# Weight splits at other places, square sums by array quarter, and early gate products on other banks in a fused encoder layer

## The chip, the cores and the metric

The kernel runs as one program on the eight cores of one Trainium2 chip. Every core computes the output of its own tokens, and no core talks to another. The metric is the device time of the slowest core in microseconds (us).

A core has five engines with a queue of their own each, worked off in order: TensorE (PE; its weight loads are PEld), VectorE (DVE), ScalarE (ACT), GpSimd (POOL) and SyncE (SP), which here issues the transfers. Engines wait for one another by semaphores. Matrix products write to PSUM, eight banks of 128 x 512 float32 values.

## The reference

One layer of a bidirectional encoder, for a sample of 1024 tokens and a prompt of 512, with 1024 channels; cut to its steps:

```python
mod = silu(c) @ w_ada + b_ada             # shift1, scale1, gate1, shift2, scale2, gate2
h = rmsnorm(x) * (1 + scale1) + shift1
u, q, k, v = split(h @ w_in)              # 512 columns each
f_out = fourier_mix(u, w_fmix)            # real part of a 2-D DFT, then a linear map per group
a_out = neighbourhood_attention(rms(q), rms(k), v, rpb)   # windows of 8 x 16 on the token grid
x = x + gate1 * (concat(rms(f_out), rms(a_out)) @ w_o)
h2 = rmsnorm(x) * (1 + scale2) + shift2
y = x + gate2 * ((silu(h2 @ w_gate) * (h2 @ w_up)) @ w_down)   # 2816 inner channels
```

## The kernel before

A core owns 8 columns of the token grid: 192 tokens (`OWN`), 128 of the sample and 64 of the prompt; its keys are those of 24 columns (`KEYS`, 576). Channels lie on the 128 partitions, tokens along the free dimension, so a matrix product has a 128 x 128 weight block as the stationary operand.

**Precision.** Values are float32; products run in `fp32r`, three per block: weight hi by data hi, hi by lo, lo by hi. A weight unit is 128 x 1024 values (8 blocks), 90 in all: 0 to 3 keys, 4 to 11 values and queries in turn, 12 to 15 Fourier (`UU`), 16 to 23 the projection `w_o` (`UO`), 24 to 67 gate and up in turn (`UG`), then `w_down` (`UD`). Each unit is loaded by SyncE (`load_w`, which waits until the unit that had the slot is used up), then split: ScalarE writes the rounded `w_hi` (`hi_w`, L488) and VectorE the rest `w_lo` (`lo_w`, L738; for units 31, 35, 39, ... GpSimd, L481). Where in the engines' queues a split stands is written by hand: `hi_until(n)` and `lo_until(n)` issue all splits below n that have not been issued yet. `tile_product` multiplies one block: hi by both halves of the data (L1135) and lo by the hi half (L1137, L1134).

**Order.** A DFT over the tokens and the conditioning `w_ada` come first, then keys; four rounds of values (L1194) and queries; then the attention in steps `s` = 0 to 14, in which `scores`, `turn_p` (transpose), `attend`, the Fourier products `fourier_u` (L1239) and `fourier_map`, the last conditioning units (`ADA_TURN`) and the first half of the projection (`OUT_AT`) are woven together. In each step ScalarE takes an exponential (L638), copies `pt` and `mix` (L648 to L662), and splits the unit that `SPLIT_AT` gives for the step; VectorE does that unit's low half a step later. In step 11 ScalarE copies `mrow` (L521) for `turn_mod(2)` (L1040), and in step 12 it takes the first root for the norm of the concatenation (`root_mix`); the second follows after the loop, and then come the four `mix_hl` copies of the attention half (L629).

**Conditioning products** (`ada_unit`, L1032) have 32 rows of output each, so four of them stand side by side in the quarters of the array, on 512 columns.

**Keys and values.** A key tile's root (`root_k`, L557, semaphore `k_rooted`) is the last reader of the two banks that held the tile. The values accumulate over four rounds in banks 0, 1, 2, 3 and 5, one per tile of 128 tokens; those banks held key tiles 1 and 2 before.

**Projection and second norm.** `out_mix(o, half)` makes channel tile o in bank `O_BANK[o]`. For each o ScalarE copies one half (`o_tmp`), VectorE adds the other, scales by the norm and the gate (L960 to L973) and gets `x1`, kept in `own` (`x1_ready`, two per tile); ScalarE writes the high half of row o of `h2` and the square `sqx`, VectorE the low half (`lo_h2`, L953, `h2_ready`). The sum of squares over channels is eight products with a matrix of ones, one for each o (`x1_sums`, L1340), into bank `X1_SUM`; ScalarE's root of it (`x1_rooted`, L701) and a reciprocal give the scale `r2`, which is applied after the gate and up products, so these do not wait for it.

**Gate and up.** `gate_up(j, i, ks)` multiplies blocks `ks` of tile j (i = 0 gate, 1 up) in bank `G_BANK[j % 4] + i`. Tile 0 goes row by row as `h2` gets ready; between its rows stand blocks of tile 1 (`SECOND_AT`), which wait for `x1_ready` 14 as their banks held projection tiles 4 and 6. From tile 2 on a tile runs whole, 16 block products; tile 3 waits for `x1_rooted`, tile j > 3 for `gu_added` of tile j - 4. In the loop over tiles ScalarE splits two units, then copies half of the sums (`gu_tmp`, L707); VectorE splits, adds (L999), scales by `r2` (L1006), multiplies (L990) and takes the low half (L983). Then `w_down` runs over 8 output tiles.

What the diff moves in the splits, by unit (the units of a projection tile o stand behind its `x1`):

| unit | ScalarE before | VectorE before |
|---|---|---|
| 21, 22, 23 | steps 9, 10, 11 | steps 10, 11, 12 |
| 24 | step 13 | step 14 |
| 25 | behind the four `mix_hl` copies | tile 1 |
| 26, 27, 28 | tiles 4, 6, 7 | tiles 4, 6, 7 |

## Time and profile before

| | |
|---|---|
| three timed runs, us | 373.95, 374.70, 375.02 (median 374.7) |
| the profiled execution, us | 374.15 |
| spans of cores 0 to 7, us | 370.0, 371.7, 369.4, 370.9, 370.7, 372.0, 369.5, 371.4 |
| mean granted TensorE clock | 0.999 on core 0, 0.995 on core 5, 1.000 on the others |
| busy on core 5 (share of its span) | PE 351.8 us (95%), PEld 84%, DVE 70%, ACT 57%, POOL 16% |
| DMA | 84.62 MB, mean 227 GB/s |

A span reaches from the first to the last instruction of a core; the time of an execution is longer than its slowest span, here by 2.15 us. Busy time of TensorE is modelled from matmuls that overlap, so the start of one matmul to the start of the next is the safer measure. In a row of the timeline the first number is the start, the second the length of the group, x the number of instructions, and the bracket the idle time of the engine before it, with what ended it. The clock is a share of 2.4 GHz.

### The profile page before, as it was taken

Reading aid. Unit: us, or ns where it says so; the run is one execution under the profiler, and the core shown is the slowest. Engines: PE = TensorE matmul, PEld = TensorE weight load, DVE = VectorE, ACT = ScalarE, POOL = GpSimd, SP = SyncE. Lnnn points to the kernel's source line nnn. Section 1 sums busy time; section 2 is a strip of 40 time slices with the busy share of each in tenths; the row PEclk is TensorE's granted clock in tenths of the full one; section 3 lists DMA queues with packets and bytes.
Section 4 is the critical chain, followed back from the end, with each engine's and each line's share of the span. In section 5 each row is a group of like instructions: output and inputs, shape, how many; then the busy total and the mean of one; then the engine's idle time right before and its main releaser. Section 6 shows DMA issues by size and latency. Waiting matters only on the chain.

```text
span 372.0 us, 6130 instructions; the slowest of 8 cores (369.4 to 372.0 us)
## 1 busy us (share of the span) xinstructions
PE 351.8 (95%) x2396; PEld 313.7 (84%) x2396; DVE 261.8 (70%) x466; ACT 210.7 (57%) x402; POOL 60.4 (16%) x52
## 2 busy tenths in 40 slices
PE   0899997999999999999989999999999999999996
PEld 0897577788777777767679989999999999999996
DVE  1893119526897735945455999999999999697812
ACT  4792239732813338564775579677777776576200
POOL 0000000296206700000000003523222220000000
PEclk9999999999999999999989999999999999999999
DMA  7999996993698779996951856977867868739200
GB/s 182 334 340 345 344 310 212 288 312 112 181 320 299 203 203 264 256 302 181 273 181 58 240 214 194 310 234 229 226 224 235 222 225 236 227 131 318 103 12 21
DMA packets 21052, 84.62 MB, mean 227 GB/s; under 512 B 2448, under 2 KB 4128, under 8 KB 17824
## 3 DMA queue, kind: packets, MB, share of 16 engines
q1 hardware_dynamic: 20688, 81.98, 71.2%
q0 software_dynamic: 336, 2.26, 2.0%
q8 instruction: 19, 0.31, 0.4%
q14 instruction: 9, 0.07, 0.1%
HBM read 83.44 MB, written 0.79 MB: 226 GB/s over the span
## 4 chain that ended last, share of the span: by engine, by line
PE 77%; DMA 9%; SPq 4%; DVE 4%; ACT 4%; issue 2%; DVEq 0%; ACTq 0%
PE bank L1135 31%; PE bank L1137 13%; DMA ada<-in_w_ada 7%; PE bank L1127 7%; PE bank L1194 6%; PE bank L1032 5%; PE bank L1239 4%; PE bank L1082 3%; DMA w_raw<-in_weights 2%; SPq L381 2%; PE bank L1134 2%; ACT m L541 1%; SPq L389 1%; DVE w_lo L738 1%; PE bank L1109 1%
## 5 line engine op out<-in xcount | busy, mean ns | idle before, releaser
L738 DVE TENSOR_TENSOR w_lo<-w_raw,w_hi 128x1024 fp32r<-128x1024 f32 x80 | 97.3, 1243 | 26.5 <-ACT w_hi L488 26.5
L1135 PE MATMUL bank<-h,w_hi 128*128 128x388 f32 (+1 forms) x384 | 111.5, 362 | 0.6 <-DVE w_lo L738 0.4
L488 ACT ACTIVATE w_hi<-w_raw 128x1024 fp32r<-128x1024 f32 x90 | 91.1, 1049 | 10.9 <-DMA w_raw<-in_weights 10.9
L1137 PE MATMUL bank<-h,w_lo 128*128 128x194 f32 (+1 forms) x336 | 84.6, 252 | 0.0
L1135 PEld LDWEIGHTS bank<-h,w_hi 128*128 128x128 f32 x384 | 69.2, 189 | 2.0 <-issue 0.8
L1137 PEld LDWEIGHTS bank<-h,w_lo 128*128 128x128 f32 x336 | 64.1, 191 | 0.0
L481 POOL TENSOR_TENSOR w_lo<-w_raw,w_hi 128x1024 fp32r<-128x1024 f32 x10 | 26.4, 2639 | 151.7 <-ACT w_hi L488 151.7
L1135 PE MATMUL bank<-act_hl,w_hi 128*128 128x384 f32 x176 | 50.0, 358 | 0.0
L1137 PE MATMUL bank<-act_hl,w_lo 128*128 128x192 f32 x168 | 42.1, 250 | 0.0
L1135 PEld LDWEIGHTS bank<-act_hl,w_hi 128*128 128x128 f32 x176 | 32.5, 188 | 0.0
L1137 PEld LDWEIGHTS bank<-act_hl,w_lo 128*128 128x128 f32 x168 | 32.1, 191 | 0.0
L1059 PE MATMUL bank<-ts_hi,x_hi 128*128 128x256 f32 x64 | 18.2, 306 | 10.2 <-DVE ts_hi L783 10.2
L458 POOL TENSOR_SCALAR hf<-hf,coef 128x256 f32<-128x256 f32 (+1 forms) x16 | 15.4, 979 | 70.8 <-DVE hf L355 70.8
L1032 PE MATMUL bank<-ada,silu_pad 128*32 128x512 f32 x192 | 25.4, 604 | 0.7 <-DMA ada<-in_w_ada 0.7
L990 DVE SCALAR_TENSOR_TENSOR a<-gu,sg 128x128 f32<-128x128 f32 (+1 forms) x44 | 24.7, 602 | 0.2 <-ACT sg L713 0.2
L1127 PE MATMUL bank<-h,w_hi 128*128 128x288 f32 x128 | 22.8, 300 | 1.4 <-DVE h L824 1.4
L707 ACT ACTIVATE gu_tmp<-bank 128x388 f32<-128x388 f32 x22 | 10.9, 495 | 22.0 <-PE bank L1135 22.0
L1059 PEld LDWEIGHTS bank<-ts_hi,x_hi 128*128 128x128 f32 x64 | 12.5, 208 | 12.1 <-DVE ts_hi L783 10.2
L1127 PEld LDWEIGHTS bank<-h,w_hi 128*128 128x128 f32 x128 | 18.7, 189 | 4.3 <-issue 4.0
L1194 PE MATMUL bank<-w_hi,h 128*128 128x512 f32 x64 | 20.1, 395 | 0.4 <-issue 0.4
L1135 PE MATMUL bank<-mix_hl,w_hi 128*128 128x384 f32 x64 | 19.7, 375 | 0.0
L1006 DVE TENSOR_TENSOR gu<-gu,r 128x384 f32<-128x384 f32 x22 | 17.7, 804 | 0.8
(171 smaller groups left out, 631.6 us busy)
## 6 DMA issues: line engine op xcount, KB each, us to landing
w_raw<-in_weights SPq DMA_DIRECT2D x90, 512.0 KB, 5.5
ada<-in_w_ada SPq DMA_DIRECT2D x24, 1024.0 KB, 9.1
x_raw<-in_x_tok SPq DMA_DIRECT2D x12, 512.0 KB, 12.5
nb_s<-in_bias_s POOLq DMA_DIRECT2D x1, 1536.0 KB, 10.4
...
```

The costliest lines, as they stand in the source:

```text
L458: pool.tensor_scalar(hf[:, k, :, c], hf[:, k, :, c], scalar_of(coef1, k, r), None, ALU.mult).then_inc(hf_scaled, 1)
L481: pool.tensor_tensor(w_lo[s][:], w_raw[s][:], w_hi[s][:].bitcast(F32), ALU.subtract).then_inc(w_ready["pool"], 1)
L488: act.activation(w_hi[s][:], w_raw[s][:], ACT.Copy).then_inc(w_hi_ready, 1)
L738: dve.tensor_tensor(w_lo[s][:], w_raw[s][:], w_hi[s][:].bitcast(F32), ALU.subtract).then_inc(w_ready["dve"], 1)
L990: dve.scalar_tensor_tensor(a32[:, j % 2, c], gu[:, j % 2, 1, c], gu[:, j % 2, 1, OWN + r:OWN + r + 1], sg[:, j % 2, c], ALU.add, ALU.mult) ...
L1006: dve.tensor_tensor(products, products, r2[:].unsqueeze(1).broadcast_to([128, 2, OWN]), ALU.mult).then_inc(gu_scaled, 1)
L1032: last = pe.matmul(bank[PAD * q:PAD * q + PAD, ADA_BANK[g]], silu_pad[:, k], ada[a][:, 512 * q:512 * q + 512], start=k == 0, stop=k == KT - 1)
L1059: last = pe.matmul(bank[:, k // 2, 256 * (k % 2):256 * (k % 2) + 256], x[X_BUF[t]][:, 128 * k:128 * k + 128], table[:, t], start=t == 0 an ...
L1127: last = pe.matmul(bank[:, K_BANK[j] + c, 0:KC], a[:, k], h[:, k, i, KC * c:KC * c + KC], start=k == 0 and a is hi and i == 0, stop=k == K ...
L1135: last = pe.matmul(out[:, 0:2 * n], w[0], both, start=start, stop=stop)
L1137: last = pe.matmul(out[:, 0:n], w[1], hi, start=False, stop=False)
L1194: last = pe.matmul(out, h[:, 2 * i + k, a, c], b[:, k], start=first and e == 0, stop=end and e == 2)
```

## The change

- `SPLIT_AT`: units 21, 22 and 23 are split at steps 10, 12 and 13, and no unit 24 in the loop. ScalarE splits units 24 and 25 between the second root and the `mix_hl` copies, and 26 to 29 behind tiles 0, 1, 4 and 6 of the projection (`HI_O`). VectorE splits unit 24 ahead of the projection's tiles and 25 to 28 behind tiles 0, 2, 4 and 6 (`LO_O`).
- The sum of squares: the squares of four channel tiles go to the four quarters of the array at a time, `x1_sums(0)` behind row 4 of the gates and `x1_sums(1)` behind the last early block. ScalarE copies the result (`x1_copied`), and one product with the matrix of ones, in the middle of gate tile 2, adds the quarters; the 32 equal rows of a quarter are divided out in the root's scale.
- Early blocks of tile 1: `G_BANK` gives tile 1 banks 0 and 1, and `GATE_AT` and `UP_AT` place four gate blocks behind row 3 already, without the wait for `x1_ready` 14. `X1_SUM` moves to bank 7; `D_BANK` follows `G_BANK`.
- Values: the first two token tiles wait for `k_rooted` 2 only, the wait for 3 stands before the third.
- `mods`: one addition for the four that made a third of `mod`. `turn_mod(1)` stands ahead of the last query sums.

```diff
--- before.py
+++ after.py
@@ -277,6 +277,7 @@
         mix_ready = sem("fourier_ready"), sem("attention_ready")
         o_half, o_added, o_scaled, x1_ready, x1_squared, x1_summed, x1_rooted, x1_rstd = (
             sem(n) for n in ("o_half", "o_added", "o_scaled", "x1_ready", "x1_squared", "x1_summed", "x1_rooted", "x1_rstd"))
+        x1_copied = sem("x1_copied")
         shift_hi_ready, shift_ready, h2_hi_ready, h2_ready = (
             sem(n) for n in ("shift_hi_ready", "shift_ready", "h2_hi_ready", "h2_ready"))
         gu_halved, gu_added, gu_scaled, gu_silu, act_mul, act_hi_ready, act_ready = (
@@ -298,9 +299,9 @@
         V_BANK = (0, 1, 2, 3, 5)
         S_BANK, T_BANK, U_BANK, AV_BANK, F_BANK = (0, 1), (2, 3), 5, 6, 4
         MIX_SUM = F_BANK, U_BANK
-        O_BANK, X1_SUM = (0, 1, 2, 3, 7, 4, 6, 5), 0
-        G_BANK = (2, 6, 4, 0)
-        D_BANK = (4, 5, 0, 1, 2, 3, 6, 7)
+        O_BANK, X1_SUM = (0, 1, 2, 3, 7, 4, 6, 5), 7
+        G_BANK = (2, 0, 4, 6)
+        D_BANK = (4, 5, 6, 7, 2, 3, 0, 1)
 
 
         ADA_STEP = {UK + j: ADA_GROUP + j for j in range(FT)} | {UV[j]: ADA_GROUP + FT + j for j in range(FT)}
@@ -355,7 +356,8 @@
                     eng.tensor_copy(out, part).then_inc(done, 1)
 
 
-        SPLIT_O = {1: 26, 4: 27, 6: 28, 7: 29}
+        HI_O = {0: 26, 1: 27, 4: 28, 6: 29}
+        LO_O = {0: 25, 2: 26, 4: 27, 6: 28}
 
         DOWN_LATE, DOWN_AFTER = FF - 1, 36
         DOWN_TILES = [t for t in range(KT * FF) if t != DOWN_LATE]
@@ -367,10 +369,10 @@
         U_AT = {2 * g + half: (g, half) for g in range(FT) for half in range(2)}
         F_AT = {2 * g + 3: g for g in range(FT)}
         ADA_TURN = {1: 16, 2: 17, 3: 18, 4: 19, 5: 20, 7: 21, 8: 22, 10: 23}
-        SPLIT_AT = {1: 15, 2: 16, 3: 17, 4: 18, 6: 19, 8: 20, 9: 21, 10: 22, 11: 23, 13: 24}
+        SPLIT_AT = {1: 15, 2: 16, 3: 17, 4: 18, 6: 19, 8: 20, 10: 21, 12: 22, 13: 23}
         OUT_AT = {12: 0, 13: 1, 14: 2}
         AHEAD = 7
-        SECOND_AT = {5: (0, 1, 2), 6: (3, 4, 5), 7: (6, 7)}
+        GATE_AT, UP_AT = {3: range(4), 5: (4, 5), 6: (6,), 7: (7,)}, {3: (), 5: range(4), 6: (4, 5, 6), 7: (7,)}
         A_SUM_AT = {10: (0, 1), 12: (2,)}
 
         with nc.Block() as block:
@@ -669,9 +671,9 @@
                     if s in SPLIT_AT:
                         hi_until(SPLIT_AT[s] + 1)
                 root_mix(1)
+                hi_until(26)
                 for i in range(FT):
                     hi_attention_mix(i)
-                hi_until(26)
 
                 def square_x1(o):
                     act.wait_ge(x1_ready, 2 * o + 2)
@@ -692,13 +694,15 @@
                     if o:
                         hi_h2(o - 1)
                         square_x1(o - 1)
-                    if o in SPLIT_O:
-                        hi_until(SPLIT_O[o])
+                    if o in HI_O:
+                        hi_until(HI_O[o] + 1)
                 hi_h2(KT - 1)
                 square_x1(KT - 1)
                 hi_until(split_until(UG + 1))
-                act.wait_ge(x1_summed, KT)
-                act.activation(r2[:], bank[:, X1_SUM, 0:OWN], ACT.Sqrt, scale=1.0 / D, bias=eps_t[:]).then_inc(x1_rooted, 1)
+                act.wait_ge(x1_summed, 2)
+                act.activation(sqx[:, 0], bank[:, X1_SUM, 0:OWN], ACT.Copy).then_inc(x1_copied, 1)
+                act.wait_ge(x1_summed, 3)
+                act.activation(r2[:], bank[:, X1_SUM, OWN:2 * OWN], ACT.Sqrt, scale=1.0 / (PAD * D), bias=eps_t[:]).then_inc(x1_rooted, 1)
 
                 def ff_halves(j):
                     act.wait_ge(w_used, UG + 2 * j + 2)
@@ -793,12 +797,11 @@
                 def mods(g):
 
                     dve.wait_ge(mod_turned, g + 1)
-                    for q in range(4):
-                        a = 2 * KT * g + FT * q
-                        dve.tensor_tensor(mod[:, a:a + FT],
-                                          bank[:, ADA_BANK[g], 0:32].rearrange("p (i g r) -> p i g r", g=4, r=2)[:, :, q],
-                                          vec[:, V_BADA + a:V_BADA + a + FT].unsqueeze(2).broadcast_to([128, FT, 2]), ALU.add
-                                          ).then_inc(mod_ready, 1)
+                    a = slice(2 * KT * g, 2 * KT * g + 2 * KT)
+                    bias = vec[:, V_BADA + a.start:V_BADA + a.stop].rearrange("p (q i) -> p i q", i=FT)
+                    dve.tensor_tensor(mod[:, a].rearrange("p (q i) r -> p i q r", i=FT),
+                                      bank[:, ADA_BANK[g], 0:32].rearrange("p (i q r) -> p i q r", q=4, r=2),
+                                      bias.unsqueeze(3).broadcast_to([128, FT, 4, 2]), ALU.add).then_inc(mod_ready, 4)
 
                 def coefs(out, m, gain, count):
                     dve.wait_ge(mod_ready, 4 * count)
@@ -953,6 +956,7 @@
                     dve.scalar_tensor_tensor(h2[:, k, 1, c], own[:, k, c], scalar_of(coef2, k, r), h2[:, k, 0, c].bitcast(F32),
                                              ALU.mult, ALU.subtract).then_inc(h2_ready, 1)
 
+                lo_until(25)
                 dve.wait_ge(own_in, 16)
                 for o in range(KT):
                     i = o % 2
@@ -972,8 +976,8 @@
                     for r, c in PARTS:
                         dve.scalar_tensor_tensor(own[:, o, c], o_sum[:, i, c], mod_of(GATE1, o, r), own[:, o, c], ALU.mult, ALU.add
                                                  ).then_inc(x1_ready, 1)
-                    if o in SPLIT_O:
-                        lo_until(SPLIT_O[o])
+                    if o in LO_O:
+                        lo_until(LO_O[o] + 1)
                 lo_h2(KT - 1, 0)
                 lo_h2(KT - 1, 1)
 
@@ -1173,6 +1177,8 @@
                     for k in range(2):
                         for m in range(5):
                             if i == 0 and k == 0 and m == 0:
+                                pe.wait_ge(k_rooted, 2)
+                            if i == 0 and k == 0 and m == 2:
                                 pe.wait_ge(k_rooted, FT - 1)
                                 pe.wait_ge(hf_dve, 3)
                             if i == 0 and k == 1 and m == 0:
@@ -1309,8 +1315,8 @@
                     if s + 1 < STEPS and s % 3 == 1:
                         scores(s + 1)
                     if s == 0:
+                        turn_mod(1)
                         query_sums(FT - 1)
-                        turn_mod(1)
                     if 0 <= s - 2 < STEPS:
                         turn_p(s - 2)
                     if 0 <= s - 3 < STEPS and (s - 3) % 3:
@@ -1335,9 +1341,13 @@
                         out_mix(OUT_AT[s], 0)
 
 
-                def x1_sums(o):
-                    pe.wait_ge(x1_squared, o + 1)
-                    pe.matmul(bank[:, X1_SUM, 0:OWN], ones_all[:], sqx[:, o], start=o == 0, stop=o == KT - 1).then_inc(x1_summed, 1)
+                def x1_sums(half):
+
+                    pe.wait_ge(x1_squared, 4 * half + 4)
+                    for q in range(4):
+                        last = pe.matmul(bank[PAD * q:PAD * q + PAD, X1_SUM, 0:OWN], ones_all[:, 0:PAD], sqx[:, 4 * half + q],
+                                         start=half == 0, stop=half == 1)
+                    last.then_inc(x1_summed, 1)
 
                 mix_sums(1, a_squared, (FT - 1,))
                 pe.wait_ge(pt_ready, STEPS)
@@ -1350,10 +1360,6 @@
                     if o >= AHEAD:
                         out_mix(o, 0)
                     out_mix(o, 1)
-                    if o == KT - 3:
-                        x1_sums(0)
-                x1_sums(1)
-                x1_sums(2)
 
 
                 def gate_up(j, i, ks):
@@ -1365,12 +1371,13 @@
                     pe.wait_ge(h2_ready, 2 * k + 2)
                     for i in range(2):
                         gate_up(0, i, (k,))
-                    if k >= 3:
-                        x1_sums(k)
-                    for m in SECOND_AT.get(k, ()):
-                        pe.wait_ge(x1_ready, 2 * 7)
-                        for i in range(2):
-                            gate_up(1, i, (m,))
+                    if k == 4:
+                        x1_sums(0)
+                    if k in GATE_AT:
+                        for i, blocks in enumerate((GATE_AT[k], UP_AT[k])):
+                            for m in blocks:
+                                gate_up(1, i, (m,))
+                x1_sums(1)
                 for j in range(2, FF):
                     if j < 3:
                         pe.wait_ge(x1_ready, 2 * KT)
@@ -1380,6 +1387,10 @@
                         pe.wait_ge(gu_added, j - 3)
                     for i in range(2):
                         gate_up(j, i, range(KT))
+                        if (j, i) == (2, 0):
+                            pe.wait_ge(x1_copied, 1)
+                            pe.matmul(bank[:, X1_SUM, OWN:2 * OWN], ones_all[:], sqx[:, 0], start=True, stop=True
+                                      ).then_inc(x1_summed, 1)
 
 
                 for t in DOWN_TILES:
```

## Rows read from the trace of the kernel before

**Rows 1.** Spans and mean granted TensorE clock of the cores.

```profile
core 1: 371.7 us, clock 1.000
...
core 5: 372.0 us, clock 0.995
```

**Rows 2.** Busy time by stage, core 5 (PE, PEld, DVE, ACT, POOL; clock, DMA).

```profile
226.00:319.00 93.00, 93.00 (x646) 93.00 (x645) 90.65 (x133) 65.66 (x121) 25.47 (x10) 1.00 0.79 240
191.60:195.00 3.40, 3.40 (x21) 2.69 (x21) 2.21 (x7) 1.26 (x3) 0.00 (x0) 0.52 0.02 6
```

**Rows 3.** Start of the values: chain of core 5, timeline of core 1.

```profile
99.69 0.42 issue
...
100.65 0.77 ACT L557 ACTIVATE rk<-bank,eps_t 128x576 f32<-128x576 f32 x1
...
101.51 0.70 PE L1194 MATMUL bank<-w_hi,h 128*128 128x512 f32 x2 [1.10 <-DVE w_lo L738]
```

**Rows 4.** Timeline of the attention tail, core 5: VectorE, ScalarE, TensorE.

```profile
182.88 0.55 DVE L910 CUSTOM_DVE_ANT_0 p<-bank,nb_s 128x384 f32<-128x384 f32 x1
...
183.78 1.06 ACT L488 ACTIVATE w_hi<-w_raw 128x1024 fp32r<-128x1024 f32 x1 [0.60 <-DMA w_raw<-in_weights]
...
184.74 0.60 ACT L638 ACTIVATE p<-p,p_stat 128x384 f32<-128x384 f32 x1
...
186.54 1.06 ACT L488 ACTIVATE w_hi<-w_raw 128x1024 fp32r<-128x1024 f32 x1 [0.20 <-DMA w_raw<-in_weights]
...
189.18 0.60 ACT L521 ACTIVATE mrow<-bank 128x512 f32<-128x512 f32 x1
...
189.83 0.83 PE L1040 MATMUL bank<-pick,mrow 128*128 128x8 f32 x6 [1.04 <-ACT mrow L521]
```

**Rows 5.** TensorE's waits on core 1: total us, times, longest.

```profile
PE bank L1040 <- ACT mrow L521: 0.7, 1, 0.7
PE bank L1273 <- ACT mix L657: 0.7, 1, 0.7
...
PE bank L1151 <- ACT sqq L606: 0.4, 1, 0.4
```

**Rows 6.** Timeline of the projection and first gates, core 5: VectorE, TensorE.

```profile
205.90 0.35 DVE L960 TENSOR_TENSOR gu<-bank,o_tmp 128x192 f32<-128x192 f32 x1
...
207.65 1.22 DVE L738 TENSOR_TENSOR w_lo<-w_raw,w_hi 128x1024 fp32r<-128x1024 f32 x1
...
208.78 0.35 DVE L960 TENSOR_TENSOR gu<-bank,o_tmp 128x192 f32<-128x192 f32 x1
...
210.23 0.35 DVE L960 TENSOR_TENSOR gu<-bank,o_tmp 128x192 f32<-128x192 f32 x1
...
211.98 0.35 DVE L960 TENSOR_TENSOR gu<-bank,o_tmp 128x192 f32<-128x192 f32 x1
...
213.44 0.81 PE L1340 MATMUL bank<-sqx,ones_all 128*128 128x192 f32 x4
...
219.84 0.45 PE L1135 MATMUL bank<-h,w_hi 128*128 128x388 f32 x1 [0.41 <-DVE w_lo L738]
```

**Rows 7.** Conditioning unit in the chain; square sums (min/median/max ns), core 5.

```profile
98.70 0.99 PE bank L1032 x8
...
L1340 PE MATMUL bank<-sqx,ones_all x16: 323/326/349, 209.7 to 224.8; 128*128 128x192 f32 x16
```

**Rows 8.** Timeline of the first feed-forward tiles, core 5: ScalarE, VectorE, GpSimd.

```profile
225.12 0.42 ACT L701 ACTIVATE r<-bank,eps_t 128x192 f32<-128x192 f32 x1
...
225.96 0.56 DVE L999 TENSOR_TENSOR gu<-bank,gu_tmp 128x388 f32<-128x388 f32 x1 [0.45 <-ACT gu_tmp L707]
...
228.29 2.35 DVE L738 TENSOR_TENSOR w_lo<-w_raw,w_hi 128x1024 fp32r<-128x1024 f32 x2
...
239.48 2.21 DVE L1006 TENSOR_TENSOR gu<-gu,r 128x384 f32<-128x384 f32 x1
...
238.88 2.39 POOL L481 TENSOR_TENSOR w_lo<-w_raw,w_hi 128x1024 fp32r<-128x1024 f32 x1 [3.32 <-ACT w_hi L488]
```

## Prediction

> **What bounds the kernel now.** I read the spans of all cores first, then the busy time by stage, then TensorE's waits and the chain of waits, and last the timelines of the stages that the diff touches. The time is that of the slowest core: core 5 at 372.0 us, core 1 at 371.7 [rows 1]. The execution took 374.15 us, 2.15 us more than core 5's span, and the three timed runs have a median of 374.7, 0.55 above it. I sum against 374.15 and carry the 0.55 along at the end.
>
> From 226 to 319 us TensorE is busy for 93.00 of 93.00 us and VectorE for 90.65 [rows 2]; nothing that only shortens other engines can move that stage. There 646 matmul records make 323 pairs (a hi product and a lo product), 0.288 us a pair, and a feed-forward tile of 16 pairs takes 4.6 us. So a gain has to come from the places ahead of 226 us where TensorE waits or does work that can be dropped, and the diff touches three of them.
>
> **Start of the values.** On core 5 TensorE loses 0.42 us before the first values product [rows 3]. On core 1 it loses 1.10 us; the row blames VectorE's split, but ScalarE's third key root ends at 100.65 + 0.77 = 101.42, and TensorE starts at 101.51 [rows 3], so what it waits for is `k_rooted` 3. The change asks there for `k_rooted` 2 only, one root earlier, and for 3 ahead of the third token tile, which is two tiles later: 6 products of 512 columns. A pair of 388 and 194 columns takes 0.288, so by columns these take 1.5, more than 1.10. The wait goes on both cores: 0.4 on core 5, 1.1 on core 1. What would be late next is the fourth root before the first query tile, several products later. Lower bound nothing, if a later wait took it back; I find none up to the end of the queries, where TensorE runs without a gap, and the waits after that follow TensorE's own products, so they move with it.
>
> **Tail of the attention.** ScalarE's queue is the bound here. At 183.78 it splits unit 21 after waiting 0.60 for its transfer, at 186.54 unit 22 after 0.20 [rows 4], and the exponentials behind them are late; TensorE then waits 1.04 us for `mrow` at 189.83. The change has no split at step 9, unit 21 at step 10, none at step 11 and unit 22 at step 12, behind the root, where ScalarE waits for TensorE anyway. New chain: the score row of step 10 is complete at 182.88 + 0.55 = 183.43; the exponential of step 10 starts then; from it to the next split takes 186.54 - 0.20 - 184.74 = 1.60; from that split (now unit 21, whose transfer had landed by 183.78) to `mrow` 189.18 - 186.54 = 2.64. That gives 183.45 + 1.60 + 2.64 = 187.7 in place of 189.18: 1.5 us on core 5. TensorE's own work then leaves about 0.4 of its 1.04 wait. Core 1 waits 0.7 for `mix` and 0.7 for `mrow` there [rows 5]; less the same rest that is 1.1. Bounds: 0, if transfers of units 21 or 22 came so late that they block at the new steps too, and the sum of both waits, 1.4 on core 1.
>
> Core 5 has one more cost: from 191.6 to 195.0 its mean granted clock is 0.52 [rows 2], that is 1.2 in place of 2.4 GHz, right after the stretch in which TensorE waited most. 3.4 us at 0.52 do the work of 1.8, so 1.6 is lost. With the waits shorter I expect full clock; core 1 shows none of it.
>
> **The two splits put ahead of the attention rows.** Units 24 and 25 now stand on ScalarE between the second root and the four `mix_hl` copies: two splits of 1.0. VectorE needs in the same gap a reciprocal, a product and the first scaled row; ScalarE waits for that today, so the cost is nothing. Without that cover the first attention product would be up to 2 us late. Behind them queue the `mix_hl` copies, which VectorE and then TensorE wait for.
>
> **Projection and first gates.** VectorE sets this stage. Its tiles cost 1.75 us (205.90 to 207.65, and 210.23 to 211.98) or, right after a split, 1.45 (208.78 to 210.23), and a split 1.13 [rows 6]. New order: unit 24 in the idle time ahead of tile 0; then 25 after tile 0, 26 after 2, 27 after 4, 28 after 6. With tile 0 ending at 205.90 in the old time frame: 205.90 + 1.13 + 1.45 + 1.75 (tile 2 done 210.2) + 1.13 + 1.45 (tile 3 done 212.8) + 1.75 + 1.13 (215.7) + 1.45 (217.2) + 1.75 + 1.13 (tile 7 starts 220.0). The low half of row k of `h2` is done about 1.1 to 1.4 into tile k + 1.
>
> TensorE ends the projection at 213.44 with two sums ahead of the gates and one inside; without the latter it is there at 213.1. Rows 0 to 3 and four early gate blocks run to 216.55; row 4 waits until 216.9; row 5, behind the first quarter sums, until 218.7; eight pairs later, at 221.0, row 6 until 221.2. After that 10 pairs (2.9) and the second quarter sums (0.5) end at 224.6. Before, from the start of the second pair at 219.84 [rows 6], 20 pairs and two sums of about 0.3 lead to 226.2. So 1.5 is gained (0.1 kept back for what the waits add on restart), less the new sum inside the third tile (0.33): 1.1 taken. Early products on banks 0 and 1 are what makes this possible: they need no longer wait for row 6 of `x1`. Bounds: TensorE without any wait would take 32 pairs and two groups from 213.1, to 223.3 (2.5 gained after the new sum), and with VectorE 1.1 us later than reckoned nothing is gained.
>
> For a quarter group the nearest rows are the conditioning products: four quarters of 512 columns in 0.99, against 0.326 for one record of a full sum of 192 [rows 7]. By columns 0.99 becomes 0.37; I take 0.5, between that and four sums one after another, 1.3. The first group is hidden in the wait for row 5; only the second counts. The Trainium skill, TensorEngine Tiling (Array Packing), Key Properties, says that a change of tiling mode drains the engine, which speaks against quarter groups between full products. If each of the two switches of the second group cost a whole record, 0.33, the sum would be 0.65 worse; the 0.99 of a group amid full products bears out no such price.
>
> **Added waits.** ScalarE now waits for the quarter sums, copies, and waits again for the last sum, which TensorE issues half a tile (2.3) later. Behind that wait queue the root and the first `gu_tmp` copy, and for those VectorE: in the old order root to add takes 225.96 - 225.12 = 0.84 [rows 8]; now the first add comes at about 3.7 after the third tile's start instead of with it, and VectorE idles some 3.5 us. Since it is nearly full until 319 [rows 2], it stays late. Is that cover enough? From the add to the split of unit 32 it takes 228.29 - 225.96 = 2.33, the split 1.2, so unit 32 is ready 7.2 after the third tile's start; TensorE wants it two tiles and a sum later, at 9.6. 2.4 us to spare: cost nothing. If the cover is gone, each further us costs one.
>
> **At nothing.** The swap of `turn_mod` and the query sums ends a 0.4 wait [rows 5], but TensorE's next wait is for VectorE's score rows, which stand behind two splits, so it waits there longer; one `mod` addition for four hides under TensorE's products; the bank lists keep each bank's order of reuse.
>
> **Sum.** Core 5: 372.0 - 0.4 - 1.5 - 1.6 - 1.1 = 367.4. Core 1: 371.7 - 1.1 - 1.1 - 1.1 = 368.4, now the slowest; the others start lower and lose 0.4 + 1.1 or more. 368.4 + 2.15 = 370.6, 3.6 below 374.15; with the 0.55 a median of 371.1.
>
> **Rivals.**
> - *The low clock stays or moves.* The waits for rows 4 to 6 (some 1.2 us together) or the rest of the tail bring 1.2 GHz once on the slowest core. For: core 5 shows it after similar waits. Against: the other seven cores have a mean clock of 0.999 or more, with like waits on some. Plus 1.6: 372.7. Chance 0.12.
> - *VectorE does not get through the projection sooner*, or late splits stall the early feed-forward tiles: GpSimd's splits block VectorE (0.56 becomes 2.21 while GpSimd works from 238.88 [rows 8]), and one such collision more takes 1.65 of the 2.4 to spare, two of them 0.9 too much. Gain of that stage 0: 372.2. The Trainium skill, SBUF — State Buffer, Who interferes with whom, describes this as an exclusive lock on a shared port pair, held for the whole instruction; the 2.21 agrees with it. Chance 0.12.
> - *The splits still wait for transfers*, so the tail gains nothing: 371.1 + 1.1 = 372.2. Chance 0.05. That all four parts come to nothing, 374.7: 0.04.
> - *Slower:* VectorE, not TensorE, sets the pace of the feed-forward tiles. It has 2.35 us free in 93, 0.23 for two tiles, and starts 3.5 late. If each GpSimd split cost it p more than now, ten of them are 10 (p - 0.23) less 2.4 to spare; the 3.6 gained is gone at p = 0.83, and at p = 1.2 the time is 371.1 + 7.3 = 378.4. Against: a collision costs 1.65 now, and while GpSimd's split takes 2.39 it can hardly cost more than that, so p stays below 0.74 unless GpSimd gets slower too. Chance 0.03.
>
> **Chances and range.** The forecast has 0.64, between 369.7 (the gates' upper bound, 1.4 more) and 372.0. The 8-in-10 range reaches to the first three rivals: 369.7 to 372.9. A change of 0.3% (1.1 us) is about what a measurement here can tell from none; faster than 373.6 has 0.91 (the first four cases, 0.93, less 0.02 where two of the rivals meet), within it 0.06, slower 0.03.
>
> **What would show it.** No idle ahead of the first values product on any core; no transfer wait of ScalarE in front of the exponentials of steps 10 and 11 and `mrow` some 1.5 us sooner after the last `ut` copy on core 5; granted clock 1.00 from 190 to 196; tile 7 of the projection starting about 14.2 us after tile 1's old place, three short TensorE waits for `h2`; the third feed-forward tile 1.5 sooner after the projection's start; VectorE idle for 3.5 us just ahead of its first feed-forward add, and no TensorE wait behind it. I am wrong if TensorE waits for `w_lo` between 230 and 260, or if a lower clock shows in that stage or the tail.

## The result and the profile after

The changed kernel takes 371.27 us (median of 369.75, 371.27 and 371.51) against 374.86 for the kernel before on the same chip: a ratio of 0.9891 with a 95% interval of 0.9854 to 0.9928. A later set gave 371.10 us and 0.9893 (0.9853 to 0.9933). Executions in which one die ran at a lowered clock are left out here and below; the median on record, 371.39 us, counts one of them. The forecast was 371.1 us, in a range of 369.7 to 372.9.

The profiled execution took 371.27 us, 2.17 more than the span of its slowest core. The spans and clocks of three cores, which answer to [rows 1]:

```profile
core 1: 367.7 us, clock 1.000
...
core 3: 369.1 us, clock 0.998
...
core 5: 366.5 us, clock 1.000
```

Core 1 lost 4.0 us and core 5 lost 5.5; of that, 0.6 and 1.1 lie ahead of the values, where the change does nothing that the rows show, and are an earlier start. The slowest core is now core 3, not core 1: all its stages are as long as those of the other cores, but the conditioning unit behind its first keys starts at 74.45 us, 0.9 later than core 1's did before (73.56). Over the profiled executions of this study this unit starts between 71.7 and 75.2, and from it to the last conditioning unit ahead of the values it is 25.7 in the mean of every kernel, so this start decides here which core is last.

The span can be cut at events that every core has: (a) the last conditioning unit ahead of the values, (b) the first values product, (c) the copy of the last query tile, (d) the last `ut` copy, (e) `mrow`, (f) the copy of the second shift into `h2` at the projection's start, (g) the last gate copy. Such lengths repeat from core to core within 0.05 us where nothing is wrong, much finer than whole times. From (b) to (c) it is 41.7 us and from (g) to the end 53.3 in every kernel below; of the rest:

| us | before | after |
|---|---|---|
| values, a to b | 1.48 to 1.49; cores 1 and 7: 2.16, 2.17 | 0.99 to 1.00 on all |
| attention, c to d | 36.28 to 36.44 | 36.26 to 36.34 |
| its tail, d to e | 10.01 to 11.20 | 9.46 to 9.47 on all |
| start of the projection, e to f | 13.54 to 13.56; core 5: 14.93 | 13.54 to 13.58 on all |
| projection, gates, feed-forward, f to g | 114.55 to 114.58 | 113.61 to 113.66 |

The start of the values on core 1, ScalarE and TensorE (start, duration, engine, line, operation). The third key root ends at 100.12, after the products have begun, and no idle time stands ahead of them; 1.10 did in [rows 3]:

```profile
99.38 0.74 ACT L559 ACTIVATE rk<-bank,eps_t 128x576 f32<-128x576 f32 x1
...
99.72 0.73 PE L1200 MATMUL bank<-w_hi,h 128*128 128x512 f32 x2
```

The tail of the attention on core 5. Where [rows 4] have a split of unit 21 with a DMA wait of 0.60 in front, then the exponential, and another split with 0.20, the exponential of step 10 now comes first; one split (unit 21, no wait) stands ahead of `mrow`, which follows it by 2.63 us, and TensorE's wait fell from 1.04 to 0.42:

```profile
181.88 0.62 ACT L640 ACTIVATE p<-p,p_stat 128x384 f32<-128x384 f32 x1 [0.29 <-DVE p_stat L913]
...
183.37 1.06 ACT L490 ACTIVATE w_hi<-w_raw 128x1024 fp32r<-128x1024 f32 x1
...
186.00 0.60 ACT L523 ACTIVATE mrow<-bank 128x512 f32<-128x512 f32 x1
...
186.65 1.06 PE L1044 MATMUL bank<-pick,mrow 128*128 128x8 f32 x8 [0.42 <-ACT mrow L523]
```

Busy time by stage on core 5, in the stretches of [rows 2]: the granted clock between 191.6 and 195 is 1.00 (2.4 GHz) where it was 0.52, and VectorE is still nearly full in the feed-forward tiles:

```profile
226.00:319.00 93.00, 93.00 (x647) 93.00 (x646) 90.06 (x141) 66.10 (x128) 22.57 (x9) 1.00 0.77 231
191.60:195.00 3.40, 3.40 (x25) 3.36 (x25) 2.54 (x3) 2.66 (x6) 0.00 (x0) 1.00 0.12 20
```

All of TensorE's waits from 95 us on, core 3 (total, times, longest); the `mix` and `sqq` waits of [rows 5] are gone, and a wait for VectorE's score rows has grown to 0.7:

```profile
PE bank L1219 <- DVE p_stat L913: 0.7, 1, 0.7
PE bank L1139 <- DVE h L956: 0.5, 1, 0.5
PE bank L1044 <- ACT mrow L523: 0.4, 1, 0.4
PE bank L1245 <- ACT ut L620: 0.3, 1, 0.3
PE bank L1275 <- ACT pt L651: 0.3, 1, 0.3
```

Projection, gates and first feed-forward tiles on core 3 (answers to [rows 6] and [rows 8]): VectorE's split of unit 25 behind tile 0, tiles 1 and 7; TensorE's first quarter group, row 5 behind it, the last sum; ScalarE's root; then VectorE's first addition, the splits of units 32 and 33, and a rescaling next to GpSimd's split of unit 35.

```profile
203.95 1.22 DVE L742 TENSOR_TENSOR w_lo<-w_raw,w_hi 128x1024 fp32r<-128x1024 f32 x1
205.09 0.35 DVE L964 TENSOR_TENSOR gu<-bank,o_tmp 128x192 f32<-128x192 f32 x1
...
218.09 0.35 DVE L964 TENSOR_TENSOR gu<-bank,o_tmp 128x192 f32<-128x192 f32 x1
...
215.63 0.53 PE L1348 MATMUL bank<-sqx,ones_all 128*32 128x192 f32 x8
216.62 0.44 PE L1139 MATMUL bank<-h,w_hi 128*128 128x388 f32 x1 [0.46 <-DVE h L956]
...
225.16 0.49 PE L1392 MATMUL bank<-sqx,ones_all 128*128 128x192 f32 x2
...
225.69 0.42 ACT L705 ACTIVATE r<-bank,eps_t 128x192 f32<-128x192 f32 x1 [2.47 <-PE bank L1392]
...
226.53 0.56 DVE L1003 TENSOR_TENSOR gu<-bank,gu_tmp 128x388 f32<-128x388 f32 x1 [3.62 <-ACT gu_tmp L711]
...
228.86 2.35 DVE L742 TENSOR_TENSOR w_lo<-w_raw,w_hi 128x1024 fp32r<-128x1024 f32 x2
...
234.38 2.18 DVE L1010 TENSOR_TENSOR gu<-gu,r 128x384 f32<-128x384 f32 x1
...
232.70 3.44 POOL L483 TENSOR_TENSOR w_lo<-w_raw,w_hi 128x1024 fp32r<-128x1024 f32 x1 [7.55 <-ACT w_hi L490]
```

From tile 1 to tile 7 VectorE needs 13.0 us, by the prediction's working 13.0 (220.0 less 207.03). The third tile of TensorE starts at 222.75, behind the second quarter group, 18.8 after tile 0's end (forecast: 224.6 less 205.90, 18.7). VectorE's idle time ahead of the first addition is 3.62 (forecast 3.5), and TensorE waits nowhere from there to the end of the stage.

### The profile page after: what moved, and what is told of

Same layout as the page of the kernel before. It is cut to its first block, busy times and chain, and to the rows that moved or that the text cites. A ratio compares the mean times of both kernels' runs of the same rounds, so it can differ in the third digit from the quotient of the medians.

```text
span 369.1 us, 6122 instructions; the slowest of 8 cores (366.5 to 369.1 us)
## 1 busy us (share of the span) xinstructions
PE 349.1 (95%) x2398; PEld 310.3 (84%) x2398; DVE 258.5 (70%) x457; ACT 209.1 (57%) x403; POOL 59.3 (16%) x52
## 4 chain that ended last, share of the span: by engine, by line
PE 76%; DMA 9%; DVE 5%; SPq 5%; ACT 3%; issue 1%; DVEq 0%; ACTq 0%
PE bank L1139 31%; PE bank L1141 13%; DMA ada<-in_w_ada 9%; PE bank L1131 7%; PE bank L1200 6%; PE bank L1245 4%; PE bank L1036 4%; SPq L391 2%; SPq L383 2%; PE bank L1138 2%; DVE w_lo L742 2%; ACT m L543 1%; PE bank L1113 1%; PE bank L1086 1%; PE bank L1072 1%
## 5 line engine op out<-in xcount | busy, mean ns | idle before, releaser
L742 DVE TENSOR_TENSOR w_lo<-w_raw,w_hi 128x1024 fp32r<-128x1024 f32 x80 | 97.6, 1246 | 25.8 <-ACT w_hi L490 25.7
L483 POOL TENSOR_TENSOR w_lo<-w_raw,w_hi 128x1024 fp32r<-128x1024 f32 x10 | 25.2, 2519 | 145.1 <-ACT w_hi L490 145.1
L1010 DVE TENSOR_TENSOR gu<-gu,r 128x384 f32<-128x384 f32 x22 | 28.1, 1275 | 0.8
L717 ACT ACTIVATE sg<-gu 128x128 f32<-128x128 f32 (+1 forms) x44 | 14.0, 366 | 18.5 <-DVE gu L1010 18.5
L1131 PEld LDWEIGHTS bank<-h,w_hi 128*128 128x128 f32 x128 | 18.7, 189 | 4.2 <-issue 3.9
L1139 PE MATMUL bank<-mix_hl,w_hi 128*128 128x384 f32 x64 | 18.9, 364 | 0.0
L1063 PE MATMUL bank<-ts_lo,x_hi 128*128 128x256 f32 x64 | 17.5, 294 | 0.0
## 6 DMA issues: line engine op xcount, KB each, us to landing
x_raw<-in_x_tok SPq DMA_DIRECT2D x12, 512.0 KB, 12.2
```

The lines of the kernel that those rows point to most:

```text
L483: pool.tensor_tensor(w_lo[s][:], w_raw[s][:], w_hi[s][:].bitcast(F32), ALU.subtract).then_inc(w_ready["pool"], 1)
L742: dve.tensor_tensor(w_lo[s][:], w_raw[s][:], w_hi[s][:].bitcast(F32), ALU.subtract).then_inc(w_ready["dve"], 1)
L1010: dve.tensor_tensor(products, products, r2[:].unsqueeze(1).broadcast_to([128, 2, OWN]), ALU.mult).then_inc(gu_scaled, 1)
L1063: last = pe.matmul(bank[:, k // 2, 256 * (k % 2):256 * (k % 2) + 256], x[X_BUF[t]][:, 128 * k:128 * k + 128], table[:, t], start=t == 0 an ...
L1131: last = pe.matmul(bank[:, K_BANK[j] + c, 0:KC], a[:, k], h[:, k, i, KC * c:KC * c + KC], start=k == 0 and a is hi and i == 0, stop=k == K ...
L1139: last = pe.matmul(out[:, 0:2 * n], w[0], both, start=start, stop=stop)
```

## Experiments

### The values' wait alone

The kernel before with this edit only:

```
                             if i == 0 and k == 0 and m == 0:
-                                pe.wait_ge(k_rooted, FT - 1)
+                                pe.wait_ge(k_rooted, 2)
+                            if i == 0 and k == 0 and m == 2:
+                                pe.wait_ge(k_rooted, FT - 1)
```

> The kernel before, with only the two waits at the start of the values changed. Theory (the parts are separate): from the last-but-one conditioning unit to the first values product 1.00 us on every core (before 1.48 to 1.49 on six cores, 2.16 on cores 1 and 7); every later stage as before to within 0.1 us, that is 41.7 to the last query copy, 36.3 to the last ut copy, 10.0 to 11.2 to mrow, 13.5 from there to the h copy, 114.6 to the last gate copy; time about 0.5 us (0.14%) below before, too little to tell from none by the time alone. If a low clock shows on a core in the projection in this run, it belongs to the waits of the attention's tail, which stay. Rival (a later wait takes it back): 1.00 at the values, but 42.2 or more from there to the last query copy, and no gain by the end of the queries.

Measured: 374.62 us, ratio 0.9989 (0.9954 to 1.0024). The values start in 1.00 us on all cores; 41.7 follow, and 36.3 on six cores (36.4 and 36.6 on two), about as expected. The tail does not stay as it was: 10.3 to 12.2 us. From event (a) to `mrow` the mean of the eight cores is 90.37 us, against 90.42 before: in this one execution all that the values had gained was gone by `mrow`. ScalarE's split of unit 21, the issue of its transfer by SyncE (the first of the four) and TensorE's waits on core 7 show where. The kernel before, then this one:

```profile
178.77 2.63 SPq L405 DMA_DIRECT2D w_raw<-in_weights  x4
...
184.91 1.06 ACT L488 ACTIVATE w_hi<-w_raw 128x1024 fp32r<-128x1024 f32 x1 [1.07 <-DMA w_raw<-in_weights]
```

```profile
177.16 2.10 SPq L405 DMA_DIRECT2D w_raw<-in_weights  x4
...
184.28 1.06 ACT L488 ACTIVATE w_hi<-w_raw 128x1024 fp32r<-128x1024 f32 x1 [2.06 <-DMA w_raw<-in_weights]
```

```profile
PE bank L1275 <- ACT mix L657: 2.2, 1, 2.2
PE bank L1040 <- ACT mrow L521: 0.7, 1, 0.7
```

The split of unit 21 waits 2.06 us for its transfer here; the kernel before had 1.07 on this core. The issue did come sooner with TensorE: on every core of every kernel it stands within 0.02 us of the last `ut` copy, 79.1 us behind event (a) here and 80.2 before on this core. ScalarE is ready for the split 5.1 us behind the issue in both kernels (184.28 - 2.06 - 177.16 and 184.91 - 1.07 - 178.77); where it needs no wait, as on core 6 before, it starts the split 4.95 behind the issue. What differs is how long the transfer took: 7.1 against 6.1 us, and 6.12 against 5.46 in the mean of eight cores. Over the 104 cores profiled in this study it takes 4.6 to 7.3 us. The means of one execution lie between 5.5 and 6.1, the two with the old values wait at 5.46 and 5.86, so no run shows that the new wait makes it longer.

The spans of all executions tell more than this one profile: their mean over the cores is 370.67 us (10 executions) against 371.15 (19), 0.48 less (0.2 to 0.75). At the values 0.66 were gained in the mean of the profiled cores. So the rival, that a later wait takes the gain back, holds for part of it at most.

In this run it is core 3 whose clock drops (0.50 from 194 to 196, 14.93 from e to f); its two waits in the tail are 1.2 each. Core 7 waits 2.2 and 0.7 and keeps its clock.

### The split moves alone

The kernel before with the new places of the late splits (`HI_O`, `LO_O`, the order around `hi_attention_mix`) and

```
-        SPLIT_AT = {..., 8: 20, 9: 21, 10: 22, 11: 23, 13: 24}
+        SPLIT_AT = {..., 8: 20, 10: 21, 12: 22, 13: 23}
```

> The kernel before, with only the late weight splits (units 21 to 29) at their new places. Theory: from the last ut copy to mrow 9.5 us on every core (before 10.0 to 11.2), granted clock 1.00 on every core between 190 and 196 us, so 13.5 from mrow to the h copy on every core; in the projection and gates only a small gain, at most 0.4 of 114.6, since rows 6 and 7 of x1 still hold the early gate products back; time 1 to 3 us below before. Rival A (the splits wait for their transfers at the new steps too): 10 or more to mrow on the slowest cores and a split with idle time ahead of it at step 10 or 12. Rival B (the low clock has nothing to do with the length of the tail's waits): a core with 0.5 or so for 3 us after a tail of 9.5. Rival C (the moved splits make the whole gain of the projection, the banks and the quarter sums none): 113.6 from the h copy to the last gate copy.

Measured: 373.2 us, 0.9944 (0.9926 to 0.9961). From `ut` to `mrow` 9.46 to 9.48 on all cores, clock 1.00 between 190 and 196, 13.53 to 13.57 from e to f on all: rivals A and B fall for this execution. In another one core of eight has a mean clock of 0.995, as core 5 had before; where its low clock lies no trace shows. From f to g 114.50, 0.06 less than before, so rival C falls too: the moved splits open the tail and give nothing in the projection by themselves. The mean from (a) to `mrow` is 89.31 us. With the first run that makes a small table, of one execution each:

| mean of 8 cores, (a) to `mrow` | old splits | new splits |
|---|---|---|
| old values wait | 90.42 | 89.31 |
| new values wait | 90.37 | 88.50 |

Taken at its word, the values' wait would be worth 0.05 us with the old splits and 0.81 with the new ones. But the lower left entry stands for an execution with long transfers, the upper left one for one with short ones (6.12 and 5.46 us). By the spans of all executions it is 0.48 with the old splits, and 1.0 (0.8 to 1.25) with the new ones, if the next kernel is set against this one and their difference from f to g, 0.54, is taken off. So some of the gain may be lost with the old splits; how much, and by what, stays open. What the new splits do is shown: the split of unit 21 now comes 6.84 us behind its transfer's issue in place of 4.95, and among the 88 cores profiled with them only five transfers took longer than that, up to 7.31.

### Full square sums in place of quarters

```
-            last = pe.matmul(bank[PAD * q:PAD * q + PAD, X1_SUM, 0:OWN], ones_all[:, 0:PAD], sqx[:, 4 * half + q],
-                             start=half == 0, stop=half == 1)
+            last = pe.matmul(bank[:, X1_SUM, 0:OWN], ones_all[:], sqx[:, 4 * half + q],
+                             start=half == 0 and q == 0, stop=half == 1 and q == 3)
```

and no copy and no final sum.

> The changed kernel, with each group of four quarter products replaced by four full products of 128 rows at the same place, one after another; no copy and no final sum inside the third tile. Theory: the first group stays hidden in the wait for row 5 of h2; the second group takes 4 times 0.28 to 0.33 = 1.1 to 1.3 us in place of 0.5, the final sum's 0.3 falls away, so the stage from the h copy to the last gate copy is 0.3 to 0.5 us longer than 113.6: 113.9 to 114.1. VectorE's first feed-forward addition comes with the start of the third tile or up to 1 us behind it instead of 3.7 us behind. Rival A (each switch into and out of quarters costs TensorE a third of a microsecond more): 113.3 to 113.6, no loss or a gain. Rival B (the late first addition costs something later): below 113.4, with less work of VectorE left over at the end.

Measured: 371.28 us, 0.9893 (0.9876 to 0.9909); from f to g 113.97, 0.33 more than with quarters, inside the theory's 113.9 to 114.1. The second group on TensorE, with the gate products around it, core 3 of this kernel and of the changed one:

```profile
220.84 0.36 PE L1136 MATMUL bank<-h,w_hi 128*128 128x388 f32 x1
221.04 1.46 PE L1345 MATMUL bank<-sqx,ones_all 128*128 128x192 f32 x8
222.21 0.47 PE L1136 MATMUL bank<-h,w_hi 128*128 128x388 f32 x1
...
222.60 0.36 PE L1136 MATMUL bank<-h,w_hi 128*128 128x388 f32 x1
```

```profile
221.99 0.36 PE L1139 MATMUL bank<-h,w_hi 128*128 128x388 f32 x1
222.28 0.53 PE L1348 MATMUL bank<-sqx,ones_all 128*32 128x192 f32 x8
222.75 0.44 PE L1139 MATMUL bank<-h,w_hi 128*128 128x388 f32 x1
...
223.12 0.36 PE L1139 MATMUL bank<-h,w_hi 128*128 128x388 f32 x1
```

A hi product is followed by the next product after 0.20, and a pair takes 0.29. So the four full sums hold TensorE up by 222.21 - 221.04 = 1.17 and by 0.39 - 0.29 = 0.10 in the pair behind them, 1.27; the quarter group by 222.75 - 222.19 = 0.56 and by 0.08, 0.64; and the last sum, by like rows, by 0.30. 1.27 - 0.64 - 0.30 = 0.33 is the loss measured. VectorE's first addition starts 22.4 us behind event f in this kernel (core 3), 2.0 sooner than in the changed one, and the stage is no shorter for it: its 0.33 is that of the sums. So the late addition costs nothing. The time itself can't tell 0.33 us apart; the stage can.

### The old banks

The changed kernel with the old `O_BANK`/`X1_SUM`, `G_BANK`, `D_BANK`, and

```
-                    if k in GATE_AT:
-                        for i, blocks in enumerate((GATE_AT[k], UP_AT[k])):
-                            for m in blocks:
-                                gate_up(1, i, (m,))
+                    for m in SECOND_AT.get(k, ()):
+                        pe.wait_ge(x1_ready, 2 * 7)
+                        for i in range(2):
+                            gate_up(1, i, (m,))
```

> The changed kernel with the old banks and the old order of the early gate products of the second pair, which wait for row 6 of x1 again; the quarter sums, the splits and the values wait stay as changed. Theory (the banks make nearly the whole gain of this stage): from the h copy to the last gate copy 114.4 to 114.8 instead of 113.6, and TensorE waits about 1 us or more for rows 4 to 6 of h2 which the early products no longer fill. Rival (VectorE's earlier rows and the cheaper sums make the gain, the banks none): 113.5 to 113.7. All earlier stages as in the changed kernel to within 0.1 us.

Measured: 373.0 us, 0.994 (0.9915 to 0.9965). From f to g 114.80 on six cores, as the theory said: the banks, with the early products that they allow, are worth 1.17 us. That is more than the whole gain of the stage, since without them the kernel with quarter sums is 0.3 worse than the one with the moved splits alone (114.50). On cores 1 and 2 it is 116.0 and 116.1. TensorE on core 1, and its stage from 218 to 220:

```profile
215.77 0.44 PE L1139 MATMUL bank<-h,w_hi 128*128 128x388 f32 x1 [1.28 <-DVE h L956]
...
217.52 0.69 PE L1139 MATMUL bank<-h,w_hi 128*128 128x388 f32 x1 [0.47 <-DVE h L956]
```

```profile
218.00:220.00 2.00, 2.00 (x9) 2.00 (x9) 2.00 (x6) 1.06 (x5) 0.00 (x0) 0.50 0.17 70
```

After waits of 1.28 and 0.47 the clock falls to 0.50 on two cores of eight, though all eight wait alike, and that costs 1.2 to 1.3 us more. This is the prediction's rival of the low clock, in a stage where the early products no longer fill the wait.

### How late VectorE may be

The changed kernel with one or three more reciprocals, their result unused, ahead of the first rescaling:

```
                         dve.wait_ge(x1_rooted, 1)
+                        for n in range(1):     # and 3
+                            after(dve, x1_lag, n)
+                            dve.reciprocal(r_mix[:, 1], r_mix[:, 0]).then_inc(x1_lag, 1)
                         dve.reciprocal(r2[:], r2[:])
```

> The changed kernel with one more reciprocal of 128x192 (1.34 us in the trace) on VectorE between the square root's arrival and the first feed-forward addition's rescaling; its result is not used. It makes VectorE 1.3 us later at the start of the feed-forward tiles. Theory (2.2 us to spare at unit 32, by the trace of the changed kernel: ready at 230.08, wanted by TensorE at 232.3): nothing changes, 113.6 us from the h copy to the last gate copy, and no TensorE wait for a low half. Rival (VectorE's lateness is carried on and costs at the end of the stage): 114 to 115.

> The same with three such reciprocals, 4.0 us. Theory: the first 2.2 are covered, the rest is a wait of TensorE for a low half at the fifth feed-forward tile, 1.8 us (1.3 to 2.5), once; 115.4 from the h copy to the last gate copy. Rival A (VectorE sets the pace once it is late): TensorE waits in several later tiles too, 117 or more. Rival B (the cover is larger than the trace shows): 113.6, no wait. If TensorE waits over 1 us, a low clock right behind that wait is possible, 1.3 us more on that core.

Measured (one execution each): with one, 371.98 us, and 114.03 from f to g, 0.40 more: the expectation of nothing failed. With three, 375.89 us, 116.80 on five cores (3.17 more, 1.8 expected) and 117.1 on three. TensorE's waits for low halves with three, on core 0, and then on core 2 with the stage behind its wait:

```profile
232.54 0.42 PE L1143 MATMUL bank<-h,w_hi 128*128 128x388 f32 x1 [1.64 <-DVE w_lo L743]
238.45 0.42 PE L1143 MATMUL bank<-h,w_hi 128*128 128x388 f32 x1 [1.05 <-DVE w_lo L743]
```

```profile
235.38 0.52 PE L1143 MATMUL bank<-h,w_hi 128*128 128x388 f32 x1 [1.64 <-DVE w_lo L743]
```

```profile
236.00:238.00 2.00, 2.00 (x9) 2.00 (x9) 1.97 (x3) 1.05 (x2) 1.25 (x1) 0.50 0.77 313
```

The first wait, at unit 32, is the 1.8 less a little: there the 2.2 to spare were real. The second, one tile on, was not in the theory. On cores 2, 3 and 7 the clock falls behind the first wait; TensorE is then so slow that the second wait doesn't occur, and the loss is 0.3, not the 1.2 or more of the other such stretches. The kernel with one reciprocal shows what is behind the second wait, VectorE and GpSimd on core 0:

```profile
231.04 0.55 DVE L1004 TENSOR_TENSOR gu<-bank,gu_tmp 128x388 f32<-128x388 f32 x1
231.63 2.68 DVE L1014 TENSOR_TENSOR gu<-gu,r 128x384 f32<-128x384 f32 x1
...
231.50 2.39 POOL L484 TENSOR_TENSOR w_lo<-w_raw,w_hi 128x1024 fp32r<-128x1024 f32 x1 [7.69 <-ACT w_hi L491]
...
236.05 0.41 PE L1143 MATMUL bank<-h,w_hi 128*128 128x388 f32 x1 [0.15 <-DVE w_lo L743]
```

In the changed kernel itself this rescaling was over (231.72, 0.56) when GpSimd's split of unit 35 began at 232.70. 1.26 us later (the added reciprocal, 225.70 to 226.96) it meets it and takes 2.68, and unit 34, which stands behind it, is late by 1.26 + 2.12 = 3.4 us. In the changed kernel TensorE wants unit 34 three tiles and one sum behind the start of its third, at 222.75 + 3 x 4.62 + 0.33 = 236.9, and it was ready at 233.8: 3.1 to spare, so by this estimate 0.3 of the 3.4 remain, against 0.40 measured over the stage. The collision is not one more but one tile sooner: in the changed kernel the same split meets the rescaling of the next tile (234.38, 2.18), behind unit 34 instead of ahead of it. If this collision is the cause, the cost must vanish when GpSimd doesn't split unit 35:

```
-LO_BY_POOL = tuple(range(UG + 7, UD, 4))
+LO_BY_POOL = tuple(n for n in range(UG + 7, UD, 4) if n != UG + 11)
```

> The kernel with one more reciprocal on VectorE, but unit 35's low half made by VectorE in place of GpSimd. Theory (the 0.4 us that the one reciprocal cost came from VectorE's rescaling meeting GpSimd's split of unit 35, 2.68 in place of 0.56 us): the rescaling takes 0.56, TensorE waits for no low half, 113.6 us from the h copy to the last gate copy, although VectorE has a split more. Rival (the lateness itself costs): 114.0 or more, and a wait for a low half.

Measured: 370.15 us (one execution), 113.64 from f to g on all cores and no wait for a low half, with the lateness still there and one split more on VectorE:

```profile
230.84 0.56 DVE L1014 TENSOR_TENSOR gu<-gu,r 128x384 f32<-128x384 f32 x1
```

So the collision ahead of unit 34 is shown as the cause of the 0.40, and the lateness alone is not one. With three reciprocals the rows are alike (the rescaling takes 2.68 there too), but no run without the collision was made.

### A long wait in the tail, with no transfer in it

```
+                    for n in range(4 if g == 2 else 0):
+                        after(act, mrow_lag, n)
+                        act.activation(mrow[:], bank[:, ADA_BANK[g]], ACT.Copy).then_inc(mrow_lag, 1)
+                    if g == 2:
+                        act.wait_ge(mrow_lag, 4)
```

> The changed kernel with four more copies of the last conditioning row on ScalarE ahead of the one that counts (the same row into the same place), some 2 us in which TensorE waits at the tail of the attention on every core with no transfer in play. Theory (a long wait of TensorE there is what brings the low clock afterwards, on some cores only): from the last ut copy to mrow 11.4 to 11.6 on every core, and on at least one of the eight, but not on all, 14.9 in place of 13.54 us from mrow to the h copy, with a granted clock near 0.5 for some 3 us. Rival (the low clock comes from the transfers or the place in time, not from the wait): 13.5 on all eight.

Measured (one execution): 375.76 us; 12.0 to `mrow`; and from e to f 14.9 to 15.2 on six cores, 16.5 and 16.6 on the other two. I expected some cores, not all. TensorE's wait and the clock on core 0:

```profile
190.34 1.06 PE L1050 MATMUL bank<-pick,mrow 128*128 128x8 f32 x8 [2.93 <-ACT mrow L529]
```

```profile
194.00:196.00 2.00, 2.00 (x14) 1.67 (x12) 1.87 (x2) 0.82 (x4) 0.00 (x0) 0.51 0.00 0
```

The stretch starts behind the wait and costs 1.4 us (1.6 on core 4), on two cores 3.0. The rival that transfers or the place in time make it falls.

### The swap

The changed kernel with `query_sums(FT - 1)` ahead of `turn_mod(1)` again.

> The changed kernel with the last query sums again ahead of turning the second conditioning group. Theory (the swap is worth nothing): a TensorE wait of 0.4 us for the last squared query tile comes back, the wait for VectorE's first score rows falls from 0.67 to 0.2 or 0.3, and from the last query copy to the last ut copy it stays 36.3 us. Rival (the swap is worth its wait): 36.7.

Measured (one execution): 370.38 us, 36.25 to 36.31 from c to d; waits of 0.4 for `sqq` and 0.2 for the score rows instead of one of 0.7. The swap is worth nothing.

### One step further

Unit 14's split moves from ahead of the attention loop to step 1, and early up blocks ahead of row 5:

```
-        SPLIT_AT = {1: 15, 2: 16, 3: 17, 4: 18, 6: 19, ...}
+        SPLIT_AT = {1: 14, 2: 15, 3: 16, 4: 17, 5: 18, 6: 19, ...}
-        GATE_AT, UP_AT = {3: range(4), 5: (4, 5), 6: (6,), 7: (7,)}, {3: (), 5: range(4), 6: (4, 5, 6), 7: (7,)}
+        GATE_AT, UP_AT = {3: range(4), 4: (), 5: (4, 5), 6: (6,), 7: (7,)}, {3: (), 4: (0, 1), 5: range(2, 6), 6: (6,), 7: (7,)}
```

> The changed kernel, taken further at two places where TensorE still waits: the split of unit 14 goes from ahead of the attention loop to step 1, units 15 to 18 one place back each, so that VectorE reaches the first score rows 1.1 us sooner; and two early up blocks of the second pair go ahead of row 5, the next four ahead of row 6. Theory: TensorE's 0.67 us wait for VectorE's first score rows goes, 35.6 to 35.8 in place of 36.3 from the last query copy to the last ut copy; row 5's 0.46 wait is filled, and the second quarter sums come behind row 7 as soon as it is ready, 113.2 in place of 113.6; together 0.9 to 1.1 us below the changed kernel, 370.2 to 370.5. Rival (other queues set these stages, the waits only move): less than 0.3 us in sum.

> The changed kernel once more, for comparison on the same chip: 371.0 to 371.7, 36.3 and 113.6 us in the two stages.

Measured: 369.37 us, 0.9849 (0.9821 to 0.9876) of the kernel before; the changed kernel beside it 371.10. From c to d 35.34 to 35.35 on six cores (35.7 and 35.8 on two), from f to g 113.38; 0.87 and 0.26 us less in the mean, against 0.9 to 1.1 in sum expected. The times differ by 1.7; whole times scatter by about one, and I count only the 1.1 of the stages as shown. In the tail the split of unit 21 waits again on two cores, whose transfers took 7.05 and 7.31 us. On core 3 it is 9.97 to `mrow`:

```profile
183.96 1.06 ACT L490 ACTIVATE w_hi<-w_raw 128x1024 fp32r<-128x1024 f32 x1 [0.37 <-DMA w_raw<-in_weights]
```

## Why the time came out near the forecast, and which steps failed

**Start of the values: the size held; what is left of it downstream was not settled.** 0.49 and 1.17 against 0.4 and 1.1. I wrote that the waits after the queries "follow TensorE's own products, so they move with it". For the wait for unit 21 in the tail that is so of the transfer's issue, not of its length, which I had not asked for: 4.6 to 7.3 us, where the old order leaves it 4.95. By itself the part is worth about 0.5 us in the spans, a little less than it gained at its place. The lower bound, "nothing, if a later wait took it back", is not borne out by them.

**Tail.** 1.59 on core 5 and 1.22 on core 1 against 1.5 and 1.1; 0.42 of the wait left against 0.4. The rival that the splits still wait for transfers has no case in the first profile of the changed kernel, but one in the second: core 6, with a transfer of 7.06 us, takes 9.71 from d to e. The last experiment has two more; it leaves the transfers the same 6.84.

**Low clock.** 1.39 measured, 1.6 taken: the length times one less the clock overstates it. That TensorE's long waits bring it is shown by the run with a wait of 2.9 us and no transfer. Which core it strikes after shorter waits is not: in the kernel before core 4 waits 0.9 and 1.0 and keeps its clock, core 5 waits 0.7 and 1.0 and loses it. In the ten profiles with 9.5 to 10.0 to `mrow` no core of eighty showed it there. Over whole executions a lowered mean clock of a core is rarer with the new splits, not gone, and where it lies no trace shows: 34 of 312 cores in the executions of the two kernels with the old splits have a mean clock of 0.996 or less, and 4 of 168 in those of four with the new ones (the changed kernel, the splits alone, the full sums, one step further).

**The two splits ahead of the attention rows** cost nothing: 13.54 from e to f with and without.

**Projection and gates.** 0.93 against 1.1. VectorE's row is as worked out (13.0, and 18.8 against 18.7 to the third tile). Two terms were mis-sized. The old order was to reach its third tile at 226.2; TensorE's rows of the kernel before, core 5, put it 0.20 ahead of this low product (a hi product to the next product), at 226.05:

```profile
226.25 0.25 PE L1137 MATMUL bank<-h,w_lo 128*128 128x194 f32 x1
```

And the quarter group, taken at 0.5, holds TensorE up by 0.64. Together 0.29, of which 0.1 had been kept back. By columns the group would take 0.37 (an estimate from the conditioning group, 0.99 x 192 / 512), so the two changes of tiling mode around it cost up to 0.27; I had held that the conditioning group bears out no such price. The Trainium skill (TensorEngine Tiling (Array Packing), Key Properties) has it that a change of tiling mode drains the engine; the 0.27 agrees in kind, but no run separates it from a fixed cost of each product. Of the three short waits that I named, one stands in the list, 0.46 for row 5; rows 4 and 6 start only 0.3 and 0.2 later than back to back, too little for the list. That the banks with their early products make the stage's gain is shown by the run without them.

**VectorE's late addition.** "2.4 us to spare" was 2.2 at unit 32, and the late addition costs nothing, both shown. "If the cover is gone, each further us costs one" is wrong as a rule: 1.3 us more already costs 0.40, because a collision with GpSimd moves ahead of the next unit of VectorE; that is the mechanism of the rival, at a place where I had not looked. In the changed kernel only the order of two starts 1.0 us apart (231.72 and 232.70) keeps it away. The Trainium skill (SBUF — State Buffer, Who interferes with whom) has it that VectorE and GpSimd share a pair of ports under an exclusive lock, that a VectorE instruction with two inputs in SBUF contends with a GpSimd instruction that reads SBUF, and that one with at most one input there, outside the two-port modes, stays clear. The rows agree. In the kernel with one more reciprocal the rescaling, both inputs in SBUF, waits out GpSimd's 2.39; and in the changed kernel, core 3, the addition, one of its inputs in a bank, takes its usual 0.55 beside GpSimd's split, and the rescaling behind it does not get through:

```profile
239.48 0.55 DVE L1003 TENSOR_TENSOR gu<-bank,gu_tmp 128x388 f32<-128x388 f32 x1
240.06 2.20 DVE L1010 TENSOR_TENSOR gu<-gu,r 128x384 f32<-128x384 f32 x1
...
239.47 2.38 POOL L483 TENSOR_TENSOR w_lo<-w_raw,w_hi 128x1024 fp32r<-128x1024 f32 x1 [3.33 <-ACT w_hi L490]
```

**The swap** at nothing: shown. **The slowest core** was to be core 1 with 368.4; it is core 3 with 369.1, by its start, and that puts 0.7 on the sum which no step of mine reached. What was added from the profiled execution to the median, 0.55, came to nothing, as the profiled execution is the median. The two errors nearly cancel, and so far the closeness of 371.1 is luck; the parts themselves hold to 0.3 us (3.3 forecast and 3.3 measured on core 1, 4.6 and 4.4 on core 5).
